# A hybrid decoder block in fp32 on one core: the low halves of the mixer's weights formed on GpSimd instead of VectorE, and the pooling branch's first product moved

### What does this kernel compute?

```python
h = rms_norm(x, g1); z = h @ w_in            # w_in: 1024 x 2560
qa, ka, va, qr, kr, vr, gr, up = split(z)    # 384,128,128,384,384,384,384,256
ya = sliding_window_attention(qa, ka, va)    # 6 query heads, 2 kv heads, window 128,
                                             # T5 bias, a sink per head
yr = silu(gr) * head_rms(retention(rot(qr), rot(kr), vr))   # 6 heads, chunks of 128
yp = pool_mixer(up)    # trailing means over 2/4/8/16 tokens minus the token,
                       # 64x64 map per group, scale per channel
x = x + concat(ya, yr, yp) @ w_out           # w_out: 1024 x 1024
x = x + square(relu(rms_norm(x, g2) @ w_up)) @ w_down       # 1024 x 4096 x 1024
return rms_norm(x, g3)
```

### What was edited?

- `split_lo` moves to POOL for units 0 to 24 and for 27 and 28. DVE keeps units 25 and 26 (`split_lo_late`).
- On POOL, the splits 2 to 11 stand ahead of everything else in a stage, 12 to 14 after i = 1, 15 to 17 after i = 3, then `rot_b(0)`, `rot_b(1)`, then 18 to 20, `rot_b(2)`, `kz_of(0)`, `kz_of(1)`, `rot_b(3)`, `windows(0)`, `kz_of(2)`, `kz_of(3)`, 21 to 23, `windows(1)`. Unit 24 stands after `ret_scale(0)`, unit 27 after `ret_scale(3)`, unit 28 ahead of the last `inv_rms2`.
- `pool_mix(0)` writes bank S1 instead of T1 and stands right behind T_UP1 instead of behind `ret_outs(0)`; `ret_scores(0)`, which writes S1 next, waits for its low half. `pool_mix(1)` stays in T1 and stands one output tile earlier.
- On ACT `yP_high` 0 and 1 move ahead accordingly, on DVE `yP_low` 0 and 1 and `pool_first(1)`, `pool_rest(1)`.

```diff
+            def split_lo(q, u):
+                pool.wait_ge(whi_done.sem, whi_done.now(q, u))
+                if u == NU:
+                    pool.wait_ge(wlo_done.sem, wlo_done.now(q, 26))
+                s = SLOT[u % NU]
+                pool.tensor_tensor(ring_lo[:, s, :], stage[:, u % STAGE, :], ring_hi[:, s, :].bitcast(F32),
+                                   ALU.subtract).then_inc(wlo_done.sem, 1)
...
             def mixer_pool(q, last):
-                rot_b(q, 0)
-                rot_b(q, 1)
-                rot_b(q, 2)
-                kz_of(q, 0)
-                kz_of(q, 1)
-                rot_b(q, 3)
-                windows(q, 0)
-                kz_of(q, 2)
-                kz_of(q, 3)
+                for u in range(2, 6):
+                    split_lo(q, u)
+                for k in range(6):
+                    split_lo(q, k + 6)
+                for i in range(8):
+                    if i == 4:
+                        rot_b(q, 0)
+                        rot_b(q, 1)
+                    if i == 6:
+                        kz_of(q, 0)
+                        kz_of(q, 1)
+                        rot_b(q, 3)
+                        windows(q, 0)
+                    if i == 7:
+                        kz_of(q, 2)
+                        kz_of(q, 3)
+                    if i % 2 == 1:
+                        for u in range(3):
+                            split_lo(q, 12 + 3 * (i // 2) + u)
+                    if i == 5:
+                        rot_b(q, 2)
                 windows(q, 1)
                 decay_state(q, 0)
                 ret_scale(q, 0)
+                split_lo(q, 24)
...
             def mixer_dve(q, last):
-                for u in range(2, 9):
-                    split_lo(q, u)
                 score_half(q, 0)
-                split_lo(q, 9)
-                split_lo(q, 10)
                 score_half(q, 1)
                 row_stats(q, 0)
-                split_lo(q, 11)
...
-                    if i in (2, 4):
-                        for u in range(3):
-                            split_lo(q, 9 + 3 * (i // 2) + u)
...
-                for u in range(21, 24):
-                    split_lo(q, u)
+                yP_low(q, 0)
                 yA_low(q, 3)
                 evac_x2(q, 0)
                 decay_scores(q, 0)
-                split_lo(q, 24)
                 evac_x2(q, 1)
+                pool_first(q, 1)
+                pool_rest(q, 1)
                 state(q, 0)
                 ret_sums(q, 0)
-                yP_low(q, 0)
...
             def pool_mix(q, cc):
...
                 if cc == 0:
+                    pe.wait_ge(sc_done.sem, sc_done.now(q, 15))
+                else:
                     pe.wait_ge(qkT_evac.sem, qkT_evac.now(q, 3))
-                else:
-                    pe.wait_ge(yPlo_done.sem, yPlo_done.now(q, 0))
-                pe.matmul(T1[:, :], poolw[:, cc, :], pooled[:, :], start=True, stop=True).then_inc(mix_done.sem, 1)
+                pe.matmul(mix_bank(cc)[:, :], poolw[:, cc, :], pooled[:, :], start=True, stop=True).then_inc(mix_done.sem, 1)
...
             def mixer_pe(q, closing):
                 proj_T(q, T_UP1)
+                pool_mix(q, 0)
                 att_out(q, 3)
...
                 ret_outs(q, 0)
-                pool_mix(q, 0)
                 out_tile(q, 2)
                 ret_scores(q, 1)
                 out_tile(q, 3)
+                pool_mix(q, 1)
                 y_transposes(q, 0)
                 out_tile(q, 4)
-                pool_mix(q, 1)
```

More of the change, by code:

```diff
@@ L493, in v_view, with mix_bank @@
             return zt[:, b, 1152:1536]
+        def mix_bank(cc):
+            return (S1, T1)[cc]
         def osb_view(b):
@@ L738, in _ @@
         def _(pool):
-            for e in (rstd_done, rstd2_done, var2_done, var_done, rotB_done, kz_done,
+            for e in (wlo_done, rstd_done, rstd2_done, var2_done, var_done, rotB_done, kz_done,
                       rg_done, v6_done, r6_done, s6_done, win_done):
@@ L848, in mixer_pool @@
                 ret_scale(q, 3)
+                if not last:
+                    split_lo(q, NU)
                 inv_rms2(q, 0)
@@ L853, in mixer_pool @@
                 inv_rms2(q, 2)
+                if not last:
+                    split_lo(q, NU + 1)
                 inv_rms2(q, 3)
@@ L857, in _ @@
                 inv_rms(0, b)
+            split_lo(0, 0)
+            split_lo(0, 1)
             with pool.Fori(0, NQ - 1) as q:
@@ L1017, in yP_high @@
                 act.wait_ge(mix_done.sem, mix_done.now(q, cc))
-                act.activation(hT_hi[:, 3 + cc, :], T1[:, :], ACT.Copy, scale=pscale[:, cc:cc + 1]).then_inc(yPhi_done.sem, 1)
+                act.activation(hT_hi[:, 3 + cc, :], mix_bank(cc)[:, :], ACT.Copy, scale=pscale[:, cc:cc + 1]).then_inc(yPhi_done.sem, 1)
             def h_evac(p, i):
@@ L1148, in mixer_act @@
                 evac_T(q, T_UP1)
+                yP_high(q, 0)
                 yA_high(q, 3)
@@ L1153, in mixer_act @@
                 ret_out(q, 0)
-                yP_high(q, 0)
+                yP_high(q, 1)
                 yR_high(q, 0)
-                yP_high(q, 1)
                 ret_out(q, 1)
@@ L1340, in _ @@
         def _(dve):
-            for e in (wlo_done, carried, xn_done, xlo_done, x2_evac, sc_done, max_done, nmax_done, sde_done, den_done, rinv_done, pn_done,
+            for e in (carried, xn_done, xlo_done, x2_evac, sc_done, max_done, nmax_done, sde_done, den_done, rinv_done, pn_done,
                       yAlo_done, rotA_done, qk_done, pm_done, R_done, ss6_done, gate_done, ya_done, y_done, yRlo_done,
@@ L1494, in yP_low @@
                 dve.wait_ge(yPhi_done.sem, yPhi_done.now(q, cc))
-                dve.scalar_tensor_tensor(out=hT_lo[:, 3 + cc, :], in0=T1[:, :], scalar=pscale[:, cc:cc + 1],
+                dve.scalar_tensor_tensor(out=hT_lo[:, 3 + cc, :], in0=mix_bank(cc)[:, :], scalar=pscale[:, cc:cc + 1],
                                          in1=hT_hi[:, 3 + cc, :].bitcast(F32), op0=ALU.mult, op1=ALU.subtract).then_inc(yPlo_done.sem, 1)
@@ L1544, in h_low, with split_lo_late @@
                                       h_hi[H_SLOT[k]][:, :, cols_of(b)].bitcast(F32), ALU.subtract).then_inc(h_sum_done, 1)
-            def split_lo(q, u):
+            def split_lo_late(q, u):
                 dve.wait_ge(whi_done.sem, whi_done.now(q, u))
-                s = SLOT[u % NU]
-                dve.tensor_tensor(ring_lo[:, s, :], stage[:, u % STAGE, :], ring_hi[:, s, :].bitcast(F32),
+                if u == 25:
+                    dve.wait_ge(wlo_done.sem, wlo_done.now(q, 24))
+                dve.tensor_tensor(ring_lo[:, SLOT[u], :], stage[:, u % STAGE, :], ring_hi[:, SLOT[u], :].bitcast(F32),
                                   ALU.subtract).then_inc(wlo_done.sem, 1)
@@ L1601, in mixer_dve @@
                         rot_add(q, 2)
-                        split_lo(q, 18)
-                        split_lo(q, 19)
                     if i == 7:
@@ L1608, in mixer_dve @@
                         gate_of(q, 3)
-                        split_lo(q, 20)
                         pool_first(q, 0)
                         pool_rest(q, 0)
-                for u in range(21, 24):
-                    split_lo(q, u)
+                yP_low(q, 0)
                 yA_low(q, 3)
@@ L1625, in mixer_dve @@
                 ret_y(q, 0)
-                pool_first(q, 1)
-                pool_rest(q, 1)
                 evac_x2(q, 3)
+                yP_low(q, 1)
                 yR_low(q, 0)
-                yP_low(q, 1)
                 evac_x2(q, 4)
@@ L1640, in mixer_dve @@
                 evac_x2(q, 7)
-                split_lo(q, 25)
+                split_lo_late(q, 25)
                 state(q, 2)
-                split_lo(q, 26)
+                split_lo_late(q, 26)
                 ret_sums(q, 2)
@@ L1668, in mixer_dve @@
                 else:
-                    split_lo(q, NU)
                     x_lo(q, 0, True)
@@ L1680, in mixer_dve @@
                     x_lo(q, 3, True)
-                    split_lo(q, NU + 1)
             dve.wait_ge(s_pm, 6)
@@ L1694, in _ @@
             dve.wait_ge(s_relw, 2)
[L1695 to L1700, removed]
+            for b in range(NB):
+                x_lo(0, b, False)
             with dve.Fori(0, NQ - 1) as q:
@@ L2178, in ret_scores @@
                 else:
-                    pe.wait_ge(sc_done.sem, sc_done.now(q, 15))
+                    pe.wait_ge(yPlo_done.sem, yPlo_done.now(q, 0))
                 for h in range(6):
```

### What did one profiled run look like?

The page is one execution under the profiler, slowest core; times in us unless marked ns, Lnnn a source line. Parts: engine busy times, 40 slices in busy tenths (PEclk is TensorE's granted clock), DMA queues, the critical chain, the costliest instruction groups (busy, mean ns, idle before and its releaser), DMA issues.

```text
span 2062.9 us, 28215 instructions
## 1 busy us (share of the span) xinstructions
PE 2036.2 (99%) x10220; PEld 1716.8 (83%) x10220; DVE 1382.3 (67%) x1948; ACT 922.5 (45%) x1557; POOL 185.9 (9%) x259
## 2 busy tenths in 40 slices
PE   8999999999999999999999999999999999999998
PEld 6988898889888987888888888878788888888886
DVE  4576458645764776877777777766766657766666
ACT  4453444445353535545546444445333334433333
POOL 1033003301320321000000000000000000000001
PEclk9999999999999999999999999999999999999999
DMA  6323322342243233577675555677956567846572
GB/s 233 102 93 108 125 95 89 109 151 76 72 159 113 74 125 109 133 172 177 162 168 149 133 153 149 154 213 204 344 223 256 221 263 313 333 189 243 221 285 82
DMA packets 101969, 349.25 MB, mean 169 GB/s; under 512 B 10395, under 2 KB 12220, under 8 KB 84412
## 3 DMA queue, kind: packets, MB, share of 16 engines
q1 hardware_dynamic: 97212, 330.54, 49.8%
q10 hardware_dynamic: 4608, 16.78, 2.1%
HBM read 270.61 MB, written 76.68 MB: 168 GB/s over the span
## 4 chain that ended last, share of the span: by engine, by line
PE 94%; DMA 2%; DVE 1%; ACT 1%; SPq 1%; issue 0%; POOLq 0%; DVEq 0%; ACTq 0%; POOL 0%
PE bank L2016 29%; PE bank L2018 28%; PE bank L2017 28%; PE bank L2125 1%; PE bank L2154 1%; DMA d_raw<-in_wdn 1%; PE bank L2139 1%; PE bank L2202 1%; PE bank L2045 1%; DMA wraw<-in_wup 1%; PE bank L2183 1%; PE bank L2205 1%; PE bank L2245 1%; PE bank L2169 1%; PE bank L2210 1%
## 5 line engine op out<-in xcount | busy, mean ns | idle before, releaser
L2016 PE MATMUL bank<-h_hi,w_lo 128*128 128x512 f32 x912 | 356.7, 391 | 4.4 <-ACT tA L1075 3.1
L2017 PE MATMUL bank<-h_lo,w_hi 128*128 128x512 f32 x912 | 355.6, 390 | 0.0
L2018 PE MATMUL bank<-h_hi,w_hi 128*128 128x512 f32 x912 | 355.4, 390 | 0.0
L2016 PE MATMUL bank<-d_hi,u_lo 128*128 128x512 f32 x896 | 349.0, 390 | 5.0 <-DVE d_lo L1888 5.0
L2018 PE MATMUL bank<-d_hi,u_hi 128*128 128x512 f32 x896 | 348.6, 389 | 0.0
L2017 PE MATMUL bank<-d_lo,u_hi 128*128 128x512 f32 x896 | 348.6, 389 | 0.0
L1225 ACT ACTIVATE u_hi<-u_raw 128x1024 fp32r<-128x1024 f32 x112 | 118.5, 1058 | 334.9 <-PE bank L2018 318.8
L1888 DVE TENSOR_TENSOR u_lo<-u_raw,u_hi 128x1024 fp32r<-128x1024 f32 x112 | 136.9, 1223 | 179.6 <-ACT u_hi L1225 179.6
L2016 PE MATMUL bank<-ring_hi,hT_lo 128*128 128x384 f32 (+1 forms) x672 | 242.7, 361 | 0.0
L2018 PE MATMUL bank<-ring_hi,hT_hi 128*128 128x384 f32 (+1 forms) x672 | 234.4, 349 | 0.0
L2017 PE MATMUL bank<-ring_lo,hT_hi 128*128 128x384 f32 (+1 forms) x672 | 234.1, 348 | 0.0
(11 more groups left out here) (198 smaller groups left out, 3161.3 us busy)
## 6 DMA issues: line engine op xcount, KB each, us to landing
u_raw<-u_dram SPq DMA_DIRECT2D x56, 1024.0 KB, 4.8
d_raw<-in_wdn SPq DMA_DIRECT2D x56, 1024.0 KB, 6.9
stage<-in_wmix SPq DMA_DIRECT2D x108, 512.0 KB, 4.2
u_dram<-ur SPq DMA_DIRECT2D x32, 1280.0 KB, 9.4
wraw<-in_wup SPq DMA_DIRECT2D x128, 256.0 KB, 3.4
e_raw<-in_wdn SPq DMA_DIRECT2D x24, 1024.0 KB, 8.9
xn<-in_x SPq DMA_DIRECT2D x16, 512.0 KB, 4.6
xq<-in_x ACTq DMA_DIRECT2D x16, 512.0 KB, 5.7
```

The costliest lines, as they stand in the source:

```text
L2016: pe.matmul(dst, al, bh, start=(first and k == 0), stop=False, skip_group_check=chain)
L2017: pe.matmul(dst, ah, bl, start=False, stop=False, skip_group_check=chain)
L2018: last = pe.matmul(dst, ah, bh, start=False, stop=(final and k == n - 1), skip_group_check=chain)
```

### How long did it take before?

| | us |
|---|---|
| median of 3 runs | 2062.85 |
| lowest, highest | 2062.31, 2064.74 |
| the profiled execution, its own time | 2064.74 |
| its span, first to last instruction | 2062.9 |
| mixer stages (four) | 23.6 to about 806, 194.3 each |
| MLP | about 806 to 2062.9 |

### What was expected?

PE, busy 2036.2 of 2062.9 us, was taken as the bound. Waits of 10.9, clock 1.6 and 1.0 at `ret_y(0)` sum to 13.5 us per stage, 54 over four: 2117 us, range 2075 to 2135.

### Did it help?

Change in run time: +2.3%.

| | before | after |
|---|---|---|
| median (lowest to highest, runs) | 2062.58 us (2061.83 to 2064.74, 4) | 2109.45 us (2108.47 to 2110.75, 4) |
| ratio, with its 95% interval | | 1.0226 [1.0208, 1.0244] |
| profiled execution: span, mean clock | 2062.9, 0.998 | 2105.5, 0.991 |

The account below looks back on a forecast made before the run.

Parts of the forecast that it names:

- One split on GpSimd: A 1024-column split on GpSimd takes 2.35 us, with 1.9 and 3.0 as bounds.
- The engines exclude each other: GpSimd and VectorE alternate on shared SBUF ports, one instruction each, so their work was added up, not overlapped.
- the first wait: Mid-stage, before the transposes of softmax(7): 21.0 us of both engines' work makes PE wait 4.2 us.
- The second part of the chain: From softmax(7) to the end of pool_rest(0), with splits 21 to 23: 12.9 us more of both engines' work.
- The wait at the pooling product: At the moved pool_mix(0), PE waits about 5 us for pool_rest(0); with the wait at softmax(7), 10.9 per stage.
- Unit 24 ahead of `ret_y(0)`: Behind ret_scale(0), this split takes the ports before ret_y(0); PE waits 1.0 us per stage at y_transposes(0).
- The clock: After long waits TensorE's clock drops; the second drop per stage costs 1.6 us, the first hides in T_UP1.
- The start of the stage: Early splits stay in cover: first evacuation about 2 us later, 1.7 us left, unless splits exceed 3.5 us.
- No change: Rival, chance 0.13: holding is rare where it matters and PE never waits, 2063 us.
- VectorE keeps the ports: Rival, chance 0.18: VectorE holds the ports over its own runs, waits 3 to 6 us per stage, 2075 to 2087.
- Faster: Rival, chance 0.03: VectorE's shorter list lets PE's matmuls start closer, about 0.5 us in four stages, 2062.
- The start breaks too: Rival, chance 0.06: splits over 3.5 us or slow GpSimd restart cost 2 to 8 us more per stage, 2140 or more.

Follow-up runs that it names:

- experiment 9: Changed kernel with rot_b(2) ahead of the GpSimd splits, splits 18 to 23 on VectorE and split 24 ahead of decay_state(0): 2061.68 us, ratio 0.9996.
- experiment 1: Kernel before with only the splits moved to GpSimd; pooling products, their bank and order as before: 2076.03 us, ratio 1.0067.
- experiment 2: Kernel before with only the pooling products moved and the first in bank S1, all splits on VectorE: 2062.01 us, ratio 0.9999.
- experiment 3: Changed kernel with splits 21 to 23 back on VectorE, behind pool_rest(0): 2076.66 us, ratio 1.0070.
- experiment 7: Changed kernel with splits 21 to 23 still on GpSimd but held until pool_rest(0) is done: 2080.27 us, ratio 1.0084.
- experiment 4: Changed kernel with split 24 ahead of decay_state(0) on GpSimd: 2103.92 us, ratio 1.0201.
- experiment 8: Changed kernel with splits 21 to 23 replaced by zero fills on GpSimd, only 4 columns still subtracted: 2075.24 us, ratio 1.0055.

### Why the prediction held, and where it was off

**What bounds the kernel: held.** PE sets the pace, relieving VectorE gave nothing; experiment 9 shows it directly (VectorE down from 119 to 104 us in the stage, the time unchanged).

**One split on GpSimd: held.** 2.35 by the slope from the 384-column product; 2.40 measured. The estimate from the Trainium skill (GPSIMD Engine Reference, section 3.1, Elementwise: 4497 ns for 2048 columns, halved to 2.25) was 6% low.

**The engines exclude each other: held, in its size too large.** The rows above show instructions of VectorE held one by one behind those of GpSimd. (The prediction has L1415 end with GpSimd's rotation at 318.3; by the earlier trace rows it ends at 319.13, so it was held until 318.3 and then did its work.) But I added the whole duration of both sides. From 331.34 to 349.82 POOL took 18.5 us for 16.4 of its own work, so VectorE's instructions, 4.6 by my list, cost it 2.1. All of that lies at the rotations (5.8 us for 4.8) and the kz (3.5 for 2.45), beside VectorE's wide instructions; the three splits took 7.14 where I had 7.05. A tiny instruction of VectorE that waits 1 to 2 us itself delays GpSimd hardly at all. The chain from the first split to the last scaling of softmax(7) was 21.0 in the sum and 17.8 in the trace. With it the first wait came out at 0.8 and not 4.2. This is the term that was mis-sized. The second part of the chain, to the end of `pool_rest(0)`, was 12.9 in the sum and 12.7 in the trace, and that close fit is in part luck. The two gates (1.0) and three of the `pool_first` instructions (0.5) ran inside or behind GpSimd's instructions and added nothing, while `rot_a(3)` was held by kz (1.58 for 0.95) and kz and the splits took 0.5 more than I had. ACT's halves for split 21 came from 350.86 on, 338.6 in the times of the trace before, and not from 342.3; that error bound nothing.

**The wait at the pooling product: held in place and cause, the total too large.** Both waits together 7.25 and not 10.9 us. How they divide differs more: 0.8 and 6.4, where I had 4.2 and about 5. That the clock and unit 24 cost 0.9 us per stage more than forecast offset a quarter of this, so the total of 46.9 against 54 looks better than its largest term. Experiments 1 to 3 and 7 show the cause from four sides: it needs splits 21 to 23 in GpSimd's list just there, and the product's new place.

**Unit 24 ahead of `ret_y(0)`: held, too small.** 1.5 and not 1.0 us; experiment 4 removes it.

**The clock: held, too small.** I took one loss of 1.6 from the MLP's rows; behind the 6.4-us wait it cost 2.0. The first wait, 0.8 us, brought no drop that the windows show.

**The start of the stage: held.** No wait of PE there in the list; splits of 2.40 stayed inside the cover.

**Rivals.** *No change* falls: its condition was both engines' work under 23 us from 319 to `pool_rest(0)`, and 30.5 was measured. *VectorE keeps the ports* falls: three `pool_first` in a row let three splits in between. *Faster* had a price of 0.5 us, and that is too small for these runs to find or exclude: in experiments 2 and 9 the 0.13 us of idle PE time in the stage is gone (195.00 busy of 195), and the time cannot be told from that of the kernel before. *The start breaks too* falls by the list of waits. The lock itself, as SBUF — State Buffer of the Trainium skill has it (section "SBUF: two separate sides"), counts for an instruction of VectorE with two inputs in SBUF only against one of GpSimd that reads SBUF; experiment 8 agrees, 0.17 us beside the fill against 2.27 beside the split.

**Open.** Whether a GpSimd instruction that reads one tile holds VectorE too. In experiment 1 the waits give 9.7 us of the 13.6; with 0.5 per stage for their restarts, an estimate from the change's own rows, they give 11.7, and the other 1.9 is not assigned.

### What carries over to other kernels?

Moving work from a half-idle VectorE to an idle GpSimd is not overlap where both read SBUF: lay the two lists out as one, and count for each instruction on PE's path the longest GpSimd instruction that may stand before it (here 2.4 us before 0.16 of work). The number moved matters less than where each stands: 19 of 27 splits cost nothing once two places in GpSimd's list were changed, and three beside a chain that PE waits for, together with a product moved up to just that chain, cost 33 us. When two edits come together, time each alone; here they were 13.6 and 0, and 46.9 together.

### What was not expected of the hardware?

- Between a short and a long instruction the price of the holding is one-sided: an instruction of 0.16 us on VectorE took 2.27 to 2.37 behind a split, while GpSimd's three splits took 7.14 to 7.39 us beside VectorE's work (7.39 in experiment 1) and 7.04 with it out of the way (experiment 7). Beside VectorE's wide instructions GpSimd pays too: a rotation 1.85 and not 1.24.
- A reduction on VectorE over one tile (128x768, 0.94 us) ran its usual 0.94 inside a split.
- A fill by GpSimd of 1020 columns (0.95 us) did not hold VectorE's 16-column instructions (0.17 us each).
